# A two-layer decoder trunk: the convolution half of an output projection is issued during the softmax, and two row broadcasts are issued between its token tiles

## The diff under test

In layer 0 each token tile's product of the convolution half (chunks 4 to 7) with the output weights is issued ahead of that tile's wait for the probabilities; `out_proj` later adds the attention half (chunks 0 to 3) into the same banks. PV, the gate, the shift and the output tiles get other banks. In both layers `out_proj` issues the shift's broadcast beside the scale's, behind the first token tile; it waits there for the copy of the second tile's `yT` and for the copy of the gate.

```diff
-        pv_banks = (4, 7)
+        pv_banks = (0, 1)
+        mix_banks = (((2, 3), (4, 5)), ((4, 5), (6, 7)))
+        mix_gate_banks = ((6, 7), (2, 3))
...
-        ht_banks = (((4, 5), (6, 7)), ((4, 5), (6, 7)), ((4, 7), (2, 3)), ((4, 5), (6, 7)))
+        ht_banks = (((4, 5), (6, 7)), ((2, 3), (4, 7)), ((4, 7), (2, 3)), ((4, 5), (6, 7)))
         scale_banks = ((0, 1), (0, 1), (4, 7), (0, 1))
-        shift_banks = ((2, 3), (2, 3), (5, 6), (2, 3))
+        shift_banks = ((2, 3), (6, 7), (5, 6), (2, 3))
...
+            def out_tile(l, t, n, ks):
+
+                w, used = landed(("out", l, n, 0))
+                for k in ks:
+                    last = mm(bank[mix_banks[l][t][n]][:, :], yT[:, k, t * P:(t + 1) * P], w[:, k, :],
+                              start=(k == 0 if l else k == 4), stop=(k == KC - 1 if l else k == 3))
+                    if k == ks[0]:
+                        behind(last)
+                if t == 1 and ks[0] == 0:
+                    state["used"] = used
+                return last
+
             def out_proj(l):
                 pe.wait_ge(modr_ready, (2, 5)[l])
-                spread_gate(l, 0, (2, 3))
-                w, used = zip(*[landed(("out", l, n, 0)) for n in range(2)])
-                if l == 0:
-                    pe.wait_ge(yconv_ready, 1)
+                spread_gate(l, 0, mix_gate_banks[l])
                 for t in range(NT):
                     pe.wait_ge(yt_act, NT * l + t + 1)
                     if l == 1:
                         pe.wait_ge(yt_dve, t + 1)
                     for n in range(2):
-                        for k in range(KC):
-                            last = mm(bank[4 + 2 * t + n][:, :], yT[:, k, t * P:(t + 1) * P], w[n][:, k, :],
-                                      start=(k == 0), stop=(k == KC - 1))
-                            if k == 0:
-                                behind(last)
-                        last.then_inc(outp_done, 1)
-                        if t == 1:
-                            state["used"] = used[n]
+                        out_tile(l, t, n, range(KC) if l else range(4)).then_inc(outp_done, 1)
                     if t == 0:
+                        pe.wait_ge(yt_act, NT * (l + 1))
                         spread_scale(2 * l + 1)
-                pe.wait_ge(gv_act, 2 * l + 1)
-                spread_shift(2 * l + 1)
+                        pe.wait_ge(gv_act, 2 * l + 1)
+                        spread_shift(2 * l + 1)
...
                 ptn = 0
+                pe.wait_ge(yconv_ready, 1)
                 for t in range(NT):
+                    pe.wait_ge(logit_read, 6 + 2 * t)
+                    for n in range(2):
+                        out_tile(l, t, n, range(4, KC))
                     pe.wait_ge(probs_ready, t + 1)
...
                     if t == 0:
                         mod_rows()
+                    else:
+                        pe.wait_ge(modr_ready, 2)
                     pe.wait_ge(pt_act, ptn // 2)
...
-                gate_vector(2 * l + 1, (2, 3))
+                gate_vector(2 * l + 1, mix_gate_banks[l])
...
-                    residual_tile(t, [bank[4 + 2 * t + n][:, :].unsqueeze(1) for n in range(2)], gv[0], outp_done, 4 * l + 2 * t)
+                    residual_tile(t, [bank[mix_banks[l][t][n]][:, :].unsqueeze(1) for n in range(2)], gv[0], outp_done, 4 * l + 2 * t)
```

## The computation

```python
for l in range(DEPTH):                                   # DEPTH = 2
    mod = silu(c) @ ada_w[l] + ada_b[l]                  # 1024 x 6144 weights a layer
    sh1, sc1, g1, sh2, sc2, g2 = split(mod, 6)
    h = rms_norm(x, norm_mix[l]) * (1 + sc1) + sh1
    y = hybrid_mixer(h, ...) if l == 0 else mlstm_mixer(h, ...)
    x = x + g1 * y
    h = rms_norm(x, norm_ffn[l]) * (1 + sc2) + sh2
    x = x + g2 * hier_moe(h, ...)                        # 32 experts, 6 MB of weights each

def hybrid_mixer(h, w_in, q_norm, k_norm, conv_w, w_out, cos, sin):
    q, k, v, iq, ik, iw, bg, cg, u = split(h @ w_in, HYB_SIZES)
    ...
    y_attn = dsa_attention(q, k, v, iq, ik, iw)          # 8 heads of 64, 64 selected keys, softmax
    y_conv = short_gated_conv(bg, cg, u, conv_w)         # 512 features, 3 taps
    return concatenate([y_attn, y_conv], axis=-1) @ w_out   # 1024 x 1024
```

## Where the time went without the edit

| | |
|---|---|
| median of 3 runs | 1381.8 us (1377.13 to 1398.96) |
| the profiled execution | 1379.89 us, span 1378.1 us |
| busy PE / DVE / ACT | 1054.0 / 396.4 / 191.1 us |
| mean granted TensorE clock | 0.891 |
| DMA | 492.00 MB, mean 357 GB/s |
| the chain that ended last | DMA 47%, PE 38%, DVE 8%, issue 3% |

### Profiler output for the unedited kernel

How to read it: one execution, slowest core, us unless ns; L and a number is a source line. 1 busy time by engine, 2 the same in 40 slices (tenths; PEclk the granted TensorE clock), 3 DMA queues, 4 the chain that set the end, 5 groups by cost and what they waited for, 6 DMA issues and landing times.

```text
span 1378.1 us, 26197 instructions
## 1 busy us (share of the span) xinstructions
PE 1054.0 (76%) x10613; PEld 629.6 (46%) x10614; DVE 396.4 (29%) x1146; ACT 191.1 (14%) x391; POOL 11.3 (1%) x21
## 2 busy tenths in 40 slices
PE   1699989778888566667679999899976667656665
PEld 0257634345555333335448544566643334324332
DVE  0318724423122222122250242713222211122213
ACT  0102211111111011101021321221110111001100
POOL 0000000000000000000000000000000000000000
PEclk9799988889889999889889999789998988898887
DMA  9996667899999999999999526447799999999995
GB/s 233 378 373 232 228 260 315 350 388 431 429 427 429 429 427 429 428 429 429 425 378 387 207 72 253 184 176 310 320 429 427 429 429 427 428 430 427 429 429 240
DMA packets 72417, 492.00 MB, mean 357 GB/s; under 512 B 5296, under 2 KB 6412, under 8 KB 47796
## 3 DMA queue, kind: packets, MB, share of 16 engines
q1 hardware_dynamic: 70576, 486.39, 86.3%
q0 software_dynamic: 1184, 3.26, 1.4%
q10 hardware_dynamic: 612, 1.70, 0.3%
HBM read 490.29 MB, written 1.05 MB: 357 GB/s over the span
## 4 chain that ended last, share of the span: by engine, by line
DMA 47%; PE 38%; DVE 8%; issue 3%; SPq 2%; ACT 2%; DVEq 0%; ACTq 0%
DMA ring<-in_moe_gu 31%; DMA ring<-in_moe_w_down 15%; PE bank L818 9%; PE bankacc L575 4%; PE bank L558 4%; PE bank L839 4%; PE bankacc L587 3%; PE bank L575 3%; SPq L385 2%; PE bank L793 2%; PE bank L803 2%; DMA ring<-in_ada_w 1%; PE bank L587 1%; DVE hbuf L1197 1%; PE bank L531 1%
## 5 line engine op out<-in xcount | busy, mean ns | idle before, releaser
L818 PE MATMUL bank<-ring,hTb 128*32 128x256 f32 x4096 | 302.6, 448 | 199.4 <-DMA ring<-in_moe_gu 155.5
L818 PEld LDWEIGHTS bank<-ring,hTb 128*32 128x32 f32 x4096 | 144.7, 125 | 326.7 <-DMA ring<-in_moe_gu 181.1
L839 PE MATMUL bank<-ring,RA 128*32 128x256 f32 x2272 | 143.8, 394 | 32.4 <-DMA ring<-in_moe_w_down 28.1
L1514 DVE TENSOR_TENSOR RA<-RA,bank 128x128 f32<-128x128 f32 x71 | 27.1, 382 | 487.6 <-ACT RA L1097 487.6
L839 PEld LDWEIGHTS bank<-ring,RA 128*32 128x32 f32 x2272 | 73.5, 112 | 89.8 <-DMA ring<-in_moe_w_down 39.4
L1526 DVE SCALAR_TENSOR_TENSOR RA<-RB,small 128x256 f32<-128x256 f32 x71 | 34.4, 485 | 213.9 <-PE bank L839 213.9
L810 PE MATMUL bankacc<-RB,RA 32*128 32x256 f32 x1168 | 90.4, 426 | 2.0 <-DVE RA L1529 2.0
L793 PE MATMUL bank<-hTb,hbuf 128*128 128x96 f32 x704 | 86.8, 283 | 4.4 <-DVE hTb L1472 4.4
L793 PEld LDWEIGHTS bank<-hTb,hbuf 128*128 128x128 f32 x704 | 83.2, 198 | 12.1 <-issue 6.7
L1097 ACT ACTIVATE RA<-bank 128x128 f32<-128x128 f32 x71 | 19.7, 278 | 463.9 <-PE bank L818 463.9
L477 PE MATMUL bankacc<-ring,cz 128*32 128x512 f32 x384 | 48.5, 648 | 38.8 <-DMA ring<-in_ada_w 33.0
(11 more groups left out here) (296 smaller groups left out, 863.5 us busy)
## 6 DMA issues: line engine op xcount, KB each, us to landing
ring<-in_moe_gu SPq DMA_DIRECT2D x128, 2048.0 KB, 39.8
ring<-in_moe_w_down SPq DMA_DIRECT2D x64, 2048.0 KB, 38.9
ring<-in_ada_w SPq DMA_DIRECT2D x24, 2048.0 KB, 19.6
ring<-in_ml_w_in SPq DMA_DIRECT2D x6, 2048.0 KB, 18.8
ring<-in_hy_w_in SPq DMA_DIRECT2D x5, 2048.0 KB, 19.9
ring<-in_hy_w_out SPq DMA_DIRECT2D x2, 2048.0 KB, 7.9
ring<-in_ml_w_out SPq DMA_DIRECT2D x2, 2048.0 KB, 19.6
gam<-in_norm_mix POOLq DMA_DIRECT2D x2, 512.0 KB, 9.7
```

The lines of the kernel that those rows point to most:

```text
L818: last = mm(bank[5][32 * j:32 * j + 32, 0:2 * P], tokens[:, KC // 2 * i + k, :], w[i][:, :, k, P * j:P * j + P], start=(i + k == 0), stop= ...
L839: last = mm(bank[6][32 * j:32 * j + 32, 0:256], HID[:, f, :], w[2][:, f, 256 * j:256 * j + 256], start=(f == 0), stop=(f == FC - 1))
```

## On the chip

Change in run time: -0.88%.

| | before | after |
|---|---|---|
| median | 1385.04 us (20 runs) | 1371.7 us (20 runs, 1362.62 to 1385.32) |
| ratio after / before | | 0.9912, 95% interval 0.989 to 0.9935 |
| the profiled execution, span | 1378.1 us | 1372.6 us |

The kernel is faster by 0.88%, 12.2 us of 1385 (9 to 15 us by the interval). The forecast was 1372 us. The two profiled executions differ by 5.5 us only. Single executions of one kernel scatter by more than that, so the reading goes by stretches inside the traces, measured from one event to another.

What follows compares the result with a forecast made beforehand. Handoffs between TensorE, VectorE and ScalarE bound two stretches, with DMA-bound experts behind; gains of 6.5, 2.5 and 3 us sum to 12, less 2 lost: 1381.8 - 10 = 1372 us, range 1363 to 1381.

Steps and rivals of the forecast that it cites:

- The experts were forecast not to get faster: Expert stretches: DMA engines 0.99 busy, so no faster, but starting from slots TensorE frees, they shift with an earlier start.
- The convolution half: Layer 0's softmax stage: issuing half of each tile's projection there fills idle time and speeds the row sum; gain 6.5 us.
- 5.7 of idle time filled: Layer 0's softmax stage: the two convolution halves fill TensorE idle times of 1.98, 2.10 and 1.58 us.
- 1 for a faster modulation row sum: Layer 0's softmax stage: two matmuls taking 2.07 us, at about half the projection's pace, speed up; 1 us added.
- The early shift: Behind layer 0's projection: VectorE finishes the first tile's norm and half the second's residual during the second tile; gain 2.5 us.
- 8.3 us between the end of the second tile and its transposes: Layer 0: residual's rest, norm and four modulation pieces leave an estimated 8.3 us where it was 11.9 us.
- Layer 1, where only the shift moves: Layer 1's projection: same order as layer 0 with fewer modulation pieces; gain 3 us.
- 2 us were to be lost: Loading of layer 0's first experts: 2 of the 12 us gained get lost where DMA was already running.
- The rival, that the inserted matmuls would run at half clock: Inserted matmuls: 1.03 us instead of 0.44 for each of 32, costing 19 us, giving 1391 us; no chance of its own.

Runs made afterwards that it cites:

- the padded kernel: The kernel before, with seven useless f32 matmuls (28 TensorE instructions) added at its very start; 1517.58 us, ratio 1.0908.

## Afterwards

### Why the prediction was right, and where its steps missed

**The main cause.** The change shortened two stretches in which TensorE, VectorE and ScalarE hand work to each other, and what stands behind them started earlier. From the last modulation piece ahead of the softmax to the first expert, layer 0 fell from 89.5 to 82.7 us; in layer 1 the way from the projection's first matmul to the experts' first gather fell from 67.1 to 63.3. That is 10.6 us in one execution of each kernel, against the 12.2 measured over 20 of each (9 to 15). That such time reaches the end was tested: with the second tile's probabilities held back so that the first expert started 24.0 us later, the whole kernel took 26 us more, within 7.

**The experts were forecast not to get faster, since they wait for weights, but to shift with the point at which they start.** This held within the scatter. From the first expert to the end of the last, layer 0 took 442 us before and 447 after, at 420 and 419 GB/s with the DMA engines busy throughout. In these two executions the first expert came 4.9 us earlier and the last ended only 0.2 us earlier, so the shift itself is seen in the delayed kernel (24.0 us at the first expert, 22.4 at the end of the last) and in the medians. Where the 4.7 us between 442 and 447 went is not settled.

**The convolution half, issued in the softmax stage of layer 0, was forecast to gain 6.5 us: 5.7 of idle time filled and 1 for a faster modulation row sum.** (The two add to 6.7.) It gained 10.1 (the stage took 18.2 us before, and 22.1 after with 13.9 us of projection in it). The idle time was sized rightly. The clock was not: before, the granted clock was 0.81 and 0.66 in the two halves of the stage, a mean between the levels of 1.2 and 2.4 GHz, and it was 1.00 after. The row sum (2.07 to 1.02 us) was seen, but the same happened to the transposes of the second tile (1.93 to 1.19 for the second eight), to the first tile's PV (1.71 to 1.08) and to the second tile's (3.69 to 1.94): 4.2 us in all. With the idle gaps of the old kernel filled by useless matmuls alone, the stage fell from 18.2 to 14.9 us. In another trace of the old stage it took 17.1 us, with the second tile's PV at full clock by itself (1.95 us), so about 1 us of this share comes and goes between executions. The Trainium skill, in "TensorE: Matmul & The Clock Gate", section "What's actually happening", puts it as "the default state is throttled, and activity releases the throttle"; the trace agrees, as work in the gaps, useful or not, went with a clock of 1.00 over the whole stage.

**The early shift was forecast to gain 2.5 us in layer 0, because VectorE would finish the first tile's norm during the second tile's matmuls.** This step failed. It priced the early shift with the second tile's 13.9 us still behind it, but the other part of the change leaves that tile 7 us in the projection, and VectorE's work on the first tile, from the scale to the shift, takes 11.4 us (202.56 to 213.99). VectorE's chain over both tiles became the path, 20.1 us from 202.56 to 222.65. The prediction put 8.3 us between the end of the second tile and its transposes, without the broadcast, where it had been 11.9 with it; it became 13.2 (209.44 to 222.65). From the gate's broadcast to these transposes the kernel went from 42.2 to 29.5 us: 12.7 us less, where 13.9 had been moved out. With the shift put back behind the second tile, and the convolution half left where the change puts it, this took the same time, 29.4 us. The same move made alone, with 13.9 us of matmuls left behind it, gained 4.1 us. Two parts that compete for the same slack do not add: from the last modulation piece to the second tile's transposes the convolution half alone gave 8.9 us, the early shift alone 4.1, and both together 8.9. The whole times do not contradict this but are too coarse to show it (ratios 0.9927 and 0.9929 alone, each within 0.005, and 0.9912 together).

**Layer 1, where only the shift moves, was forecast to gain 3 us.** From the projection's first matmul it gained 4.5 us to the second tile's transposes and 3.8 to the experts' first gather. There the second tile still has its 13.95 us, all of VectorE's work on the first tile hides behind it, and the clock stayed at 1.00 over the first of these stretches where it had been 0.94. Behind it the router's matmuls took 5.55 us instead of 3.78, which gave part of it back.

**2 us were to be lost where the DMA engines were already running.** No run shows such a loss. In the traced execution about 2 us were lost in layer 0 to the clock: waiting for VectorE, TensorE was idle for 5.12 us instead of 2.81, and what followed up to the experts' rank sums ran at 0.50 instead of 0.60 and took 18.3 us instead of 16.2. With that idle time filled it took 12.1 us. But the size of the loss is one execution's: the old kernel with 28 useless instructions at its start took 17.7 us for the same work behind 2.82 us of idle time, and the new one with the second tile's probabilities held back took 15.4 behind 5.09.

**The rival, that the inserted matmuls would run at half clock and cost 19 us.** It did not happen: 16 of them took 7.13 us, 0.44 each. The modulation pieces ahead of them run straight into them, and the granted clock was 1.00 over both halves of the stage.

So the forecast of 1372 us met the 1371.7, with misses of +3.6 us (softmax stage) and -3.7 (behind the projection) that cancelled. That it was met to 0.3 us is luck in a second way too. It was a saving of 10 us from 1381.8, the median of three runs; the median of all 20 is 1385.04, and the saving measured is 12.2. A right total is no proof of its terms.

### What to carry to other kernels

- Before pricing moved work, list the stage's short instructions that run at twice their usual duration: putting TensorE work into the gaps ahead of them buys that time too, 4.2 us here beside 5.7 us of idle time.
- When two changes use the same slack, price the second with the first already made. Here the projection's second tile shrank to 7 us and could not hide 11 us of VectorE work any more.
- Look at what the next idle gap of TensorE does behind a shortened stretch, where TensorE waits for another engine. Before you believe a difference in the whole time, compare the instruction queue's packets of both kernels: here 34 and 43 beside a difference of 1%, and 115 or 116 in kernels 8 to 11% slower.

### What the runs showed of the hardware that was not expected

**Some tens of TensorE instructions ahead of a loop made the kernel 8 to 11% slower.** Three kernels with 24 to 96 more TensorE instructions ahead of layer 0's expert loop took 1501 to 1532 us, and the old kernel with 28 more at its very start, where TensorE waits 27.9 us anyway, 1518 instead of 1389. In each the instruction queue moved 115 or 116 packets, where the kernels without them moved 34 to 52, and the loop showed waits with no releaser, the longest 11 to 13 us and 136 to 149 us in all at the gate and up matmuls between 300 and 700 us, against 15.7 us before. The added bytes over the added packets are (1.90 - 0.56) MB / 82 = 16 KB each. The Trainium skill, in "Runtime: NRT & Kernel Launch", section "Instruction fetch mechanics", says that a taken branch whose target is no longer held forces a load of it before execution goes on, and that code is loaded in blocks of 16 KiB; the size and the waits in the loop agree with it. That these loads are of the loop's own code, and whether the number of the added instructions or their place decides, is not shown. Layer 1's loop was not hit: over 400 us of it the DMA share was 0.98 in the padded kernel as in the old one. The tested change itself moved 43 packets instead of 34, and its waits with no releaser in the same part of the loop were 28.8 us instead of 15.7, while those for gate and up weights fell from 67.0 to 46.8. Whether it pays anything for that is open.

**A few microseconds of idle time decide the clock behind them, and not in proportion.** The same work, from the second tile's transposes behind layer 0's projection to the rank sums of the experts, was traced behind different idle times of TensorE:

| idle ahead | kernel | granted clock | us |
|---|---|---|---|
| 2.81 | before | 0.60 | 16.2 |
| 2.82 | before, useless matmuls at its very start | 0.51 | 17.7 |
| 4.03 | after, shift put back behind the second tile | 0.65 | 14.7 |
| 5.09 | after, second tile's probabilities held back | 0.62 | 15.4 |
| 5.12 | after | 0.50 | 18.3 |
| filled with useless matmuls | after | 0.94 | 12.1 |

In all five with idle time the router's matmuls took 6.88 us, and 3.66 with it filled. The five differ in how soon behind them the clock came back. These are single executions, and what in them sets that moment was not settled.
